# A two-layer attention and expert trunk: five reorderings around the router, the attention and the last expert block

### What does this kernel compute?

```python
a = rms_norm(h, attn_norm[i]);  z = a @ w_in[i]
o_mla = mla_group(...)           # 8 heads, q and k of 96, v of 64
o_diff = diff_group(...)         # 8 maps in 4 pairs: o = o[:, :, 0] - lam * o[:, :, 1]
                                 # then o = rms_norm(o, subln) * (1 - lambda_init)
h = h + concat(o_mla, o_diff) @ w_out[i]
m = rms_norm(h, ffn_norm[i])
g_sel = argmax(m @ w_group + b_group)                    # 1 of 4 groups
top_v, top_i = top_k(e_logits of that group, 2)          # 2 of its 8 experts
y = sum of the chosen experts, weighted: (silu(m @ w_gate) * (m @ w_up)) @ w_down
h = h + y
h = h + sigmoid(rms_norm(h, ple_norm[i]) @ w_ple_gate[i]) * (p[i] @ w_ple_proj[i])
```

### Which lines change?

- The last block's down product is written to a PSUM bank of its own (7), and PE issues it before the combine of the block before it; a new semaphore holds the readers of that bank until this combine is done.
- The token low parts are made before each tile's logits instead of after the expert counts.
- Each argmax takes its equality test and index in one instruction per tile (`(logit == max) - index/1024`, then a maximum) instead of two instructions over both tiles.
- The scaling of the keys comes after the rotation of the first tile's queries.
- The sub-norm's scaling comes before the outputs of the last two heads.

```diff
-                tt(dk4, dk4, rsq[:, 1]....broadcast_to([P, TT, 8, DHD]), ALU.mult).then_inc(s_dk.sem, 1)
-                for sign in range(2):
-                    ts(qsc[:, 0, sign], rsq[:, 0], (1 - 2 * sign) * DHD ** -0.5, None, ALU.mult)
-                dve.wait_ge(*s_dk.at(l))
+                # the same lines, now in scale_keys()
                 for t, b in enumerate((2, 4)):
+                    if t == 1:
+                        scale_keys()
                     dve.wait_ge(*s_junk.at(l, 3 + t))
...
+                    if m == MAPS + 6:
+                        sub_scale()
                     output(m)
-                    output(m + 1)
+                    ins = output(m + 1)
                     if m == MAPS + 4:
                         sub_norm()
-                sub_scale().then_inc(s_oc.sem, 1)
+                dve.wait_ge(*s_Oe.at(l))
+                dve.sem_inc(s_oc.sem, 1)
...
+                def token_low(t):
+                    dve.wait_ge(*s_th.at(l, t + 1))
+                    stt(out=tok_hl[1][:, t, :], in0=h[:, t, :], scalar=rstd[:, t:t + 1],
+                        in1=tok_hl[0][:, t, :].bitcast(F32), op0=ALU.mult, op1=ALU.subtract).then_inc(s_tl.sem, 1)
                 for t in range(TT):
+                    token_low(t)
                     dve.wait_ge(*s_rl.at(l, t + 1))
...
                 def top(src, m, eq, c, i, oh):
                     link(red_(R[m], src, AX.X, ALU.max))
-                    link(tt(R[eq], src, wide(R[m], NE), ALU.is_equal))
-                    link(stt(out=R[c], in0=R[eq], scalar=-1000.0, in1=e32, op0=ALU.mult, op1=ALU.add))
-                    link(red_(R[i], R[c], AX.X, ALU.min))
+                    for t in range(TT):
+                        ins = stt(out=rt[c][:, t, :], in0=src[:, t, :], scalar=rt[m][:, t, :],
+                                  in1=cst[:, C_E1024:C_E1024 + NE], op0=ALU.is_equal, op1=ALU.subtract)
+                    link(ins)
+                    link(red_(R[i], R[c], AX.X, ALU.max))
                     link(tt(R[oh], R[c], wide(R[i], NE), ALU.is_equal))
...
-                for t in range(TT):
-                    dve.wait_ge(*s_th.at(l, t + 1))
-                    stt(out=tok_hl[1][:, t, :], in0=h[:, t, :], ...).then_inc(s_tl.sem, 1)
...
-                output_rows(before + rounds_, rounds_, -1)
+                dve.wait_ge(*s_prev.at(l))
+                output_rows(before + rounds_, rounds_, -1, LAST_BANK)
...
-                combine(end, -2)
-                down(end, -1)
+                down(end, -1, LAST_BANK)
+                combine(end, -2).then_inc(s_prev.sem, 1)
                 combine(end, -1, stop=True)
```

More of the change, by code:

```diff
@@ L74 @@
 C_E32 = C_FD + HD
-C_G4 = C_E32 + NE
+C_E1024 = C_E32 + NE
+C_G4 = C_E1024 + NE
 C_OVER = C_G4 + NG
@@ L111, in constants @@
     c[:, C_E32:C_E32 + NE] = np.arange(NE)
-    c[:, C_G4:C_G4 + NG] = np.arange(NG)
+    c[:, C_G4:C_G4 + NG] = np.arange(NG) / 1024.0
+    c[:, C_E1024:C_E1024 + NE] = np.arange(NE) / 1024.0
     over = np.arange(P) - NE
@@ L205 @@
 PROJ_BANK = (6, 7, 0, 1)
-GU_BANK, H_BANK, Y_BANK = 4, 5, 6
+GU_BANK, H_BANK, Y_BANK, LAST_BANK = 4, 5, 6, 7
 class Stage:
@@ L363, in trunk_kernel @@
         rt = {}
-        for name, shape in dict(lg=NG + NE, gmax=1, geq=NG, gc=NG, gi=1, goh=NG, gd=NG, ge=NG, gs=1, pen=NG,
-                                ml=NE, m1=1, eq=NE, c1=NE, ml2=NE, m2=1, c2=NE,
+        for name, shape in dict(lg=NG + NE, gmax=1, gc=NG, gi=1, goh=NG, gd=NG, ge=NG, gs=1, pen=NG,
+                                ml=NE, m1=1, c1=NE, ml2=NE, m2=1, c2=NE,
                                 dm=1, e2=1, den=1, M=NE, Mpre=NE, t1=NE, t2=NE).items():
@@ L465, in trunk_kernel @@
         s_wrow = stage("wrow", 1)
+        s_prev = stage("last_but_one_summed", 1)
         s_disp = stage("disp", KD)
@@ L917, in copy_x, with y_high @@
                     act.activation(xt[:, buf], mTs[:, :, ds(first, BLK)], ACT.Copy).then_inc(s_x, 1)
-                def y_high(it, i, r):
+                def y_high(it, i, r, bank_=Y_BANK):
                     act.wait_ge(s_y, nth(it, r))
-                    act.activation(y_hl[:, 0, :], PS[:, Y_BANK, :], ACT.Copy,
+                    act.activation(y_hl[:, 0, :], PS[:, bank_, :], ACT.Copy,
                                    scale=wrow[:, ds(i * REGIONS + r, 1)]).then_inc(s_yh, 1)
@@ L942, in _ @@
                         expert(before + i, i, r)
-                y_high(before + rounds_, rounds_, -1)
+                act.wait_ge(*s_prev.at(l))
+                y_high(before + rounds_, rounds_, -1, LAST_BANK)
                 square(l, 2, 0)
@@ L1125, in _, with scale_keys @@
                             [table(rope_d[:, 1, cs], DHD, 8) for cs in range(2)], scratch, HD))
-                dve.wait_ge(*s_hrs.at(l, 2))
-                tt(dk4, dk4, rsq[:, 1].unsqueeze(3).broadcast_to([P, TT, 8, DHD]), ALU.mult).then_inc(s_dk.sem, 1)
-                for sign in range(2):
-                    ts(qsc[:, 0, sign], rsq[:, 0], (1 - 2 * sign) * DHD ** -0.5, None, ALU.mult)
-                dve.wait_ge(*s_dk.at(l))
+                def scale_keys():
+                    dve.wait_ge(*s_hrs.at(l, 2))
+                    tt(dk4, dk4, rsq[:, 1].unsqueeze(3).broadcast_to([P, TT, 8, DHD]), ALU.mult).then_inc(s_dk.sem, 1)
+                    for sign in range(2):
+                        ts(qsc[:, 0, sign], rsq[:, 0], (1 - 2 * sign) * DHD ** -0.5, None, ALU.mult)
                 for t, b in enumerate((2, 4)):
+                    if t == 1:
+                        scale_keys()
                     dve.wait_ge(*s_junk.at(l, 3 + t))
@@ L1260, in _ @@
                 R = {k: v if k[-1] in "12" and k[:-1] in ("oh", "i", "s", "w") else v[:, :, :] for k, v in rt.items()}
-                g4 = cst[:, C_G4:C_G4 + NG].unsqueeze(1).broadcast_to([P, TT, NG])
                 e32 = cst[:, C_E32:C_E32 + NE].unsqueeze(1).broadcast_to([P, TT, NE])
@@ L1275, in _ @@
                 tt(R["gd"], lgg, wide(R["gmax"], NG), ALU.subtract).then_inc(s_ra.sem, 1)
-                link(tt(R["geq"], lgg, wide(R["gmax"], NG), ALU.is_equal))
-                link(stt(out=R["gc"], in0=R["geq"], scalar=-1000.0, in1=g4, op0=ALU.mult, op1=ALU.add))
-                link(red_(R["gi"], R["gc"], AX.X, ALU.min))
+                for t in range(TT):
+                    ins = stt(out=rt["gc"][:, t, :], in0=rt["lg"][:, t, 0:NG], scalar=rt["gmax"][:, t, :],
+                              in1=cst[:, C_G4:C_G4 + NG], op0=ALU.is_equal, op1=ALU.subtract)
+                link(ins)
+                link(red_(R["gi"], R["gc"], AX.X, ALU.max))
                 link(tt(R["goh"], R["gc"], wide(R["gi"], NG), ALU.is_equal))
@@ L1297, in _ @@
                 tt(R["dm"], R["m2"], R["m1"], ALU.subtract).then_inc(s_ra.sem, 1)
-                link(ts(first_e[:, :, :], first_e[:, :, :], 1000.0, None, ALU.add))
+                link(ts(first_e[:, :, :], first_e[:, :, :], -1024.0, 1024.0, ALU.mult, ALU.add))
                 for i, a in (("i1", "t1"), ("i2", "t2")):
@@ L1307, in _ @@
                 tt(Mall[:, 3, :], rt["M"][:, 0, :], rt["M"][:, 1, :], ALU.add).then_inc(s_M.sem, 1)
-                for t in range(TT):
-                    dve.wait_ge(*s_th.at(l, t + 1))
-                    stt(out=tok_hl[1][:, t, :], in0=h[:, t, :], scalar=rstd[:, t:t + 1],
-                        in1=tok_hl[0][:, t, :].bitcast(F32), op0=ALU.mult, op1=ALU.subtract).then_inc(s_tl.sem, 1)
                 dve.wait_ge(*s_re.at(l, 2))
@@ L1418, in hidden, with output_rows @@
                        ALU.mult).then_inc(s_hid, 1)
-                def output_rows(it, i, r):
+                def output_rows(it, i, r, bank_=Y_BANK):
                     dve.wait_ge(s_y, nth(it, r))
@@ L1425, in output_rows @@
                     dve.wait_ge(s_yh, nth(it, r))
-                    stt(out=y_hl[:, 1, :], in0=PS[:, Y_BANK, :], scalar=wrow[:, ds(i * REGIONS + r, 1)],
+                    stt(out=y_hl[:, 1, :], in0=PS[:, bank_, :], scalar=wrow[:, ds(i * REGIONS + r, 1)],
                         in1=y_hl[:, 0, :].bitcast(F32), op0=ALU.mult, op1=ALU.subtract).then_inc(s_yl, 1)
@@ L1793, in turn_gu, with down @@
                     ins.then_inc(s_hTt, 1)
-                def down(it, r):
+                def down(it, r, bank_=Y_BANK):
                     pe.wait_ge(down_arrived[r % REGIONS], it * 16 + 16 * (r // REGIONS + 1))
@@ L1801, in down @@
                         for half in range(2):
-                            ins = mm(PS[half * BLK:(half + 1) * BLK, Y_BANK, :], hT[:, r % 2, k, :],
+                            ins = mm(PS[half * BLK:(half + 1) * BLK, bank_, :], hT[:, r % 2, k, :],
                                      w[:, k, half * CB:(half + 1) * CB], start=(k == 0), stop=(k == KF - 1))
@@ L1817, in combine @@
                             ins.then_inc(s_cmb.sem, 1)
+                    return ins
                 for r in range(REGIONS):
```

### Where does the old version spend its time?

The page is one execution under the profiler, slowest core; times in us unless marked ns, Lnnn a source line. Parts: engine busy times, 40 slices in busy tenths (PEclk is TensorE's granted clock), DMA queues, the critical chain, the costliest instruction groups (busy, mean ns, idle before and its releaser), DMA issues.

```text
span 901.1 us, 13503 instructions
## 1 busy us (share of the span) xinstructions
PE 827.3 (92%) x4686; PEld 464.2 (52%) x4686; DVE 317.4 (35%) x855; ACT 264.1 (29%) x616; POOL 56.9 (6%) x65
## 2 busy tenths in 40 slices
PE   4989989799999999997999899897999999999877
PEld 2445854565555555443444368555555555554443
DVE  1554841752222222222222458218322222222222
ACT  3212632323223222222310246133223222222231
POOL 0333000000000000000032210000000000000000
PEclk9999989899999999997999989898999999999999
DMA  9660000989999999999054300029799999999921
GB/s 338 220 217 4 13 1 0 405 331 418 418 418 418 417 417 419 418 413 337 0 191 148 140 13 1 0 87 420 309 417 417 419 416 418 418 419 418 407 96 47
DMA packets 55922, 243.79 MB, mean 271 GB/s; under 512 B 4048, under 2 KB 6736, under 8 KB 39248
## 3 DMA queue, kind: packets, MB, share of 16 engines
q1 hardware_dynamic: 55040, 242.33, 67.3%
q10 hardware_dynamic: 848, 1.03, 0.3%
HBM read 242.30 MB, written 1.05 MB: 270 GB/s over the span
## 4 chain that ended last, share of the span: by engine, by line
PE 74%; DVE 9%; SPq 6%; DMA 6%; issue 3%; ACT 2%; DVEq 0%; ACTq 0%
PE PS L1770 19%; PE PS L1516 12%; PE PS L1802 10%; PE PS L1842 6%; PE PS L1682 6%; PE PS L1814 6%; PE PS L1488 6%; DMA ring<-in_w_up 5%; SPq L571 3%; PE PS L1738 2%; SPq L575 2%; PE PS L1524 1%; PE PS L1531 1%; PE PS L1689 1%; SPq L518 1%
## 5 line engine op out<-in xcount | busy, mean ns | idle before, releaser
L1770 PE MATMUL PS<-ring,aT 128*64 128x256 f32 x1984 | 226.9, 382 | 6.1 <-DMA ring<-in_w_up 6.1
L1770 PEld LDWEIGHTS PS<-ring,aT 128*64 128x64 f32 x1984 | 143.0, 138 | 107.3 <-issue 46.3
L1802 PE MATMUL PS<-ring,ocat 128*64 128x512 f32 x512 | 125.5, 611 | 0.0
L1516 PE MATMUL PS<-ring,aT 128*128 128x512 f32 (+1 forms) x256 | 110.8, 589 | 9.0 <-issue 4.5
L1417 DVE TENSOR_TENSOR ocat<-ocat,PS 128x128 f32<-128x128 f32 x64 | 18.4, 288 | 210.8 <-ACT ocat L932 207.3
L1814 PE MATMUL PS<-pdt,tok 64*128 64x512 f32 x512 | 77.4, 421 | 9.1 <-DVE tok L1429 9.1
L1516 PEld LDWEIGHTS PS<-ring,aT 128*128 128x128 f32 x256 | 49.0, 195 | 67.9 <-issue 63.2
L922 ACT ACTIVATE pdt<-PS,aT 128x512 fp32r<-128x512 f32 x64 | 44.0, 687 | 115.3 <-PE PS L1802 115.3
L928 ACT ACTIVATE ocat<-PS 128x256 f32<-128x256 f32 x64 | 24.6, 384 | 181.0 <-PE PS L1770 181.0
L1814 PEld LDWEIGHTS PS<-pdt,tok 64*128 64x128 f32 x512 | 44.0, 186 | 41.9 <-issue 23.1
L1842 PE MATMUL PS<-ring,aT 128*128 128x512 f32 x128 | 57.3, 605 | 2.8 <-issue 2.8
(11 more groups left out here) (254 smaller groups left out, 778.0 us busy)
## 6 DMA issues: line engine op xcount, KB each, us to landing
ring<-in_w_gate SPq DMA_DIRECT2D x64, 1024.0 KB, 15.6
ring<-in_w_up SPq DMA_DIRECT2D x64, 1024.0 KB, 17.7
ring<-in_w_down SPq DMA_DIRECT2D x64, 1024.0 KB, 18.0
ring<-in_w_in SPq DMA_DIRECT2D x6, 2048.0 KB, 13.7
ring<-in_w_out SPq DMA_DIRECT2D x4, 2048.0 KB, 9.2
ring<-in_w_ple_gate SPq DMA_DIRECT2D x4, 2048.0 KB, 20.6
ring<-in_w_in SPq DMA_DIRECT2D x2, 1664.0 KB, 14.4
w_proj<-in_w_ple_proj SPq DMA_DIRECT2D x2, 1024.0 KB, 11.4
```

The costliest lines, as they stand in the source:

```text
L1516: ins = mm(PS[:, b, 0:n], aT[:, k, t * P:(t + 1) * P], w[:, k, :], start=(k == 0), stop=(k == KD - 1))
L1770: ins = mm(PS[half * BLK:(half + 1) * BLK, GU_BANK, 0:FF], xb, w[half][:, k, :], start=(k == 0), stop=(k == KD - 1))
L1802: ins = mm(PS[half * BLK:(half + 1) * BLK, Y_BANK, :], hT[:, r % 2, k, :], w[:, k, half * CB:(half + 1) * CB], start=(k == 0), stop=(k == ...
```

### What were the times without the change?

| | |
|---|---|
| time, median of 3 | 906.99 us |
| profiled execution: its time, its span | 902.86 us, 901.1 us |
| mean granted TensorE clock | 0.969 |
| busy: PE, VectorE, ScalarE, GpSimd | 92%, 35%, 29%, 6% |
| chain that ended last: PE, VectorE, SP's queue, DMA | 74%, 9%, 6%, 6% |
| steady expert block: its period; its down product | 6.82 us; 1.94 us |
| stream of expert weights, in most slices | 417 to 419 GB/s |
| slice at 180 to 203 us, in which the first region is released | 331 GB/s |

### What was predicted before the run?

PE's work and its short waits were taken to bound the kernel. Router 2.6, last block 3.0, queries 1.7 and sub-norm 1.0 us sum to 8.3 us per layer, 16.6 us in all: 890.5 us, between 884 and 898.

### Faster or slower?

Change in run time: -1.5%.

The changed kernel takes 892.12 us (median of 4, 890.07 to 895.03) against 905.22 us (median of 4) before: the ratio is 0.9852 with a 95% interval of 0.9822 to 0.9882, so 1.5% faster, 13.1 us by the medians. The profiled execution of the changed kernel took 895.03 us, the slowest of its four. That of the kernel before took 902.86 us; it is not one of its four (903.24 to 907.26 us) and was faster than all of them.

A forecast was written before the change was run, and what follows sets the result against it.

The forecast's parts named there:

- the main mechanism: Whole kernel: PE is busy 92% of the span, so the change is worth what it takes out of PE's waits.
- the router's part: Wait for the first scatter matrix: earlier low parts save 2.2 us, the argmax 0.4 us; together 2.6 us per layer.
- last block: Last expert block's combines: the down product in its own bank runs in the first wait; 3.0 us per layer counted.
- queries: PE's 2.1 us wait before the last projection: key scaling and two small instructions leave the way, 1.7 us per layer.
- sub-norm: End of attention: the 1.22 us scaling moves into VectorE's idle time, and PE's 1.7 us wait shrinks by 1.0 us.
- The fear that the low clock moves to the work behind: Last block: the low clock may only move to later work, so 3.0 us is counted from 2.3 and 1.5.
- they mostly fill VectorE's own idle time there; I take 0.25 us of delay back: Router: low parts made before the logits mostly use idle VectorE time; 0.25 us delay leaves 2.2 us saved per layer.
- the argmax: Router: each argmax loses one dependent step of about 0.23 us, partly paid back by an overlapped instruction; 0.4 us saved.
- The removal of 2.48 us from behind the counts: Router: VectorE's 2.48 us of token low parts leaves the 4.6 us gap before the first scatter matrix.
- The weight stream: Expert weights at 418 GB/s: the stream pauses before the first region's release, so an earlier start moves it too.
- the fear that it would be lost to the stream: Fixed stream end loses 5.3 us per layer; with low clock staying over the tail, 903 us; no separate chance given.

The follow-up runs named there:

- Attention alone: The kernel before with only the later key scaling and the earlier sub-norm scaling; ratio 0.9950 (0.9921 to 0.9980), 903.25 us.
- the router alone: The kernel before with only the low parts ahead of each tile's logits and the one-instruction argmax; ratio 0.9972 (0.9943 to 1.0002), 905.06 us.

### Why was the prediction right, and which terms were off?

The prediction was 890.5 us (884 to 898), and the kernel took 892.1. The direction held, and so did the main mechanism, but the forecast gain of 16.6 us was too large by 3.5 us (13.1 measured), and the router's part missed a wait. That the time came within 1.6 us is in part luck: the gain was taken off a median of 906.99 us for the kernel before, and beside the changed kernel that median was 905.22 us. The main cause of the measured outcome is the last expert block: with its down product in a bank of its own and nothing else changed, the kernel took 0.9926 of the time before (0.9899 to 0.9954), about 6.7 of the 13.1 us (5.4 us by the traces). Attention alone gave a ratio of 0.9950, about 4.5 us; the router alone gave 0.9972, about 2.5 us by time, and 2.9 us by its trace.

| term of the sum, per layer | forecast | measured in the traces |
|---|---|---|
| last block | 3.0 us | 2.7 |
| router | 2.6 | 1.45 |
| queries | 1.7 | 1.29 |
| sub-norm | 1.0 | 0.7 on average |
| sum for two layers | 16.6 | 12.3 |

**Last block: right in size, in other shares.** The forecast said the down product would hide a 2.3 us wait and win back 1.5 us of low clock, of which half might move elsewhere. The 1.5 us was read from layer one (3.47 us); in layer two of the same trace the product took its 1.94 us at full clock already. At full clock the stretch between the two combines went from 5.35 to 3.57 us, so the hidden part is 1.8 us: a product of 1.94 us can't hide more than itself. The rest, 0.9 us per layer on average over six stretches of either order, is clock. One pair of traces does not show it: the old order took 22.07 to 26.48 us for this stretch, by how far the clock had fallen. The fear that the low clock moves to the work behind was right. In the changed kernel the first gate product took 10.11 and 10.18 us instead of 7.03. When PE was given idle work in the waits around the last combine, the gate product took 7.11 us, the stretch took 19.89 us instead of 22.41, and the kernel 886.9 us instead of 892.1. The Trainium skill's page "TensorE: Matmul & The Clock Gate" (Part 1, What's actually happening) says that the low clock of 1.2 GHz is the resting state and that activity releases the full 2.4 GHz. The traces agree: 0.78 granted over that stretch with the waits, 1.00 with them filled.

**Router: the step that failed.** The step was "they mostly fill VectorE's own idle time there; I take 0.25 us of delay back". VectorE was idle, but GpSimd was not. While VectorE made the first low part (1.28 us, two inputs in SBUF), GpSimd's one-element power for rstd took 1.47 us instead of 0.56, and ScalarE's high part, the second low part and the logits hang on it in a chain. The second tile's logits came 1.1 us later, not 0.25: 0.92 us of it is the power, and the other 0.18 us, the low part's own share, is about what the forecast had. The run that made the first low part 8 us sooner, outside the power, shows both halves: the power took 0.56 us again and the stage lost 0.92 us more, to 15.71 us. The Trainium skill's page "SBUF — State Buffer" (SBUF: two separate sides) says that VectorE and GpSimd share a pair of ports, which an instruction with two SBUF inputs keeps for its whole length while the other engine is blocked. The trace agrees: the power ends 0.4 us after the low part does. The second error was the argmax. From the equality test to the next step it took 0.52 us before and takes 0.45 us now, once for each of the two experts, and next to nothing less for the group (0.39 and 0.38 us). From the logits to the counts that is 0.16 us in all instead of 0.4. The removal of 2.48 us from behind the counts came in as read: 5.26 us to 2.87 us.

**Queries: mis-sized.** The forecast took 1.7 us for the key product and the two small ones. The wait fell by 1.29 us, from 2.05 to 0.76. The small instructions start while the product is still ending, so their own lengths must not be added to it; the distance between the starts of the product and of what follows, 64.77 - 63.48 = 1.29 us, was the number to take.

**Sub-norm: right on average, for another reason.** The forecast moved a 1.22 us product into idle time of VectorE. That idle time was there, but the scaling's input was not: GpSimd's power runs for 1.64 us right before, and the scaling waited 1.29 us for it. With the move it took 3.97 to 4.07 us from the last copy to the transposes, whatever the clock. That is no gain on the one stretch of the old order with PE at full clock (3.87 us), and a gain on the five with PE at low clock for most of it, where its value products come late (4.70 to 5.15 us).

**The weight stream: right.** An earlier start was passed on: between the first scatter product and the last-but-one down product the lead over the kernel before went from 3.05 to 2.57 us in layer one and from 8.61 to 8.91 us in layer two. So the fear that it would be lost to the stream did not come true. The slice in which the first region is released moved 352 GB/s instead of 331, the slices behind it 417 to 419 as before, and PE waited 6.6 us in all for weights instead of 6.1.

### What carries over to other kernels?

Before work is moved into an engine's idle time, look at what the other engines do in that stretch: a VectorE instruction with two SBUF inputs beside a short GpSimd one on the critical chain cost 0.9 us here. A wait of PE can be paid twice, once as idle time and once more as low clock in the products behind it: here the second price was about 2.5 us per layer. Where the clock varies between executions, compare several traces of a stage and not one pair. And what a removed instruction is worth is the distance from its start to the start of the next, not its own length.

### What the hardware did that was not expected

- GpSimd's power on 128x1 took 1.47 us beside a VectorE instruction of 1.28 us, and 0.55 to 0.56 us otherwise: 1.47 us in both layers of all four traces with this order on VectorE, and never in the other four.
- The same stretch with the same instructions took between 22.07 and 26.48 us, by the granted clock (0.92 to 0.74): PE's idle time in it was 6.4 to 6.7 us each time.
- Added matmuls whose results nobody uses made the kernel 5.3 us faster, as long as they fitted into the waits; at about twice the amount (11 per layer instead of 5) it was 4.5 us slower than without.
